# Tokens of each 512 sorted modulo 4 on the attention side of a hybrid decoder layer

## The diff under test

Within each 512 tokens the place n = 128 r + i now holds token 4 i + r. x is loaded in that order, and so hT, q, v, the attention gate and the attention sums are in it. Keys are written back into token order when they leave PSUM, the recurrent inputs too, and the attention result when it is normalised. The values stored are in dilation-4 order, so that V2 is there at once and V1 is read back from DRAM. The items of a pair run in the order 2, 3, 0, 1, 4. The denominators of kinds 2, 3 and 4 are one matmul of 512 columns per head instead of 4 or 16. The mask has four 128-column parts and is loaded by GpSimd's queue, converted to bf16 on the way, after the last q or k transpose.

```diff
+def in_order(ap):
+    return view(ap, [[1, 128], [128, 4]])
...
-        items = [(c, j, k) ... for k in range(5) if not (c == 0 and k == 3)]
+        items = [(c, j, k) ... for k in (2, 3, 0, 1, 4) if not (c == 0 and k == 3)]
...
# s_specs: kinds 0, 1
-                    out.append((KT[rows, j, 128 * kb:128 * kb + 128], QT[rows, j, 128 * qb:128 * qb + 128], ...))
+                    out.append((K[:, 128 * kb:128 * kb + 128], view(Q[:, 32 * u:32 * u + 1], [[128, 4], [1, 32]]), ...))
# kinds 2, 3
-                    out.append((KT[rows, j, 512 * ck + r:512 * (ck + 1):4], QT[rows, j, 512 * c + r:512 * (c + 1):4], ...))
+                    out.append((K[:, 512 * ck + r:512 * (ck + 1):4], Q[:, 128 * r:128 * r + 128], ...))
# kind 4
-                    out.append((KT[rows, j, r:S:16], QT[rows, j, 512 * c + r:512 * (c + 1):16], ...))
+                    q0 = 128 * (r % 4) + r // 4
+                    out.append((K[:, r:S:16], Q[:, q0:q0 + 125:4], ...))
...
# pv_specs: kinds 0, 1
-                    mm.append((bank(bN, 128 * u, 128 * u + 128, r0, r1), V1[:, kb, h, :], ..., "N"))
-                mm.append((bank(bD, lo, 512, r0, r1), ones64, Pt[pt][:, a, lo:512], "D"))
+                    mm.append((view(N[:, 32 * u:32 * u + 1], [[128, 4], [1, 32]]), V1[:, 4 * c + u - kind, h, :], ..., "N"))
+                mm.append((view(Dn[:, 32 * u0:32 * u0 + 1], [[32, len(us)], [128, 4], [1, 32]]), ones64, P[:, 128 * u0:512], "D"))
# kinds 2, 3
-                    mm.append((bank(bN, r, 512, r0, r1)[:, ::4], V2[:, 4 * ck + r, h, :], ..., "N"))
-                    mm.append((bank(bD, r, 512, r0, r1)[:, ::4], ones64, Pt[pt][:, a, 128 * r:128 * r + 128], "D"))
+                    mm.append((N[:, 128 * r:128 * r + 128], V2[:, 4 * (c - (kind - 2)) + r, h, :], ..., "N"))
+                mm.append((Dn, ones64, P, "D"))
# kind 4
-                    mm.append((bank(bN, r, 512, r0, r1)[:, ::16], V3[:, r, h, :], ..., "N"))
-                    mm.append((bank(bD, r, 512, r0, r1)[:, ::16], ones64, Pt[pt][:, a, 32 * r:32 * r + 32], "D"))
+                    q0 = 128 * (r % 4) + r // 4
+                    mm.append((N[:, q0:q0 + 125:4], V3[:, r, h, :], P[:, 32 * r:32 * r + 32], "N"))
+                mm.append((view(Dn[:, 0:1], [[1, 4], [128, 4], [4, 32]]), ones64, P, "D"))
...
-                sp.dma_start(out=xs[blk % 4], in_=x_d[blk * 128:(blk + 1) * 128, :])
+                sp.dma_start(out=xs[blk % 4], in_=x_d[512 * c + r:512 * (c + 1):4, :])
...
-            sp.dma_start(out=vscr_d.rearrange("(b p) e -> p b e", p=128), in_=V1...)
+            sp.dma_start(out=vscr_d.rearrange("(n i r) e -> i n (r e)", n=4, r=4), in_=V2...)
-            sp.dma_start(out=V2..., in_=vscr_d.rearrange("(n i r) e -> i n (r e)", n=4, r=4))
+            sp.dma_start(out=V1..., in_=vscr_d.rearrange("(b p) e -> p b e", p=128))
...
+            pool.wait_ge(sem("t_qT"), len(QK))
+            pool.dma_start(out=maskT, in_=mask_d).then_inc(sem("ld_mask"), 16)
...
-                if i == 2:
-                    pe.wait_ge(sem("ld_v2"), 16)
+                if i == 1:
+                    pe.wait_ge(sem("ld_v1"), 16)
...
-                act.activation(out=X[:, 4:516], in_=pbank(s, 0), func=AF.Copy)
+                act.activation(out=X[:, 4:516].rearrange("p (i r) -> p i r", r=4), in_=in_order(pbank(s, 0)), func=AF.Copy)
-                act.activation(out=SGA[s % 3], in_=pbank(s, 1), func=AF.Silu)
+                act.activation(out=SGA[s % 3].rearrange("p (i r) -> p i r", r=4), in_=in_order(pbank(s, 1)), func=AF.Silu)
...
-                act.activation(out=(QT if kind == "q" else KT)[:, :, blk * 128:(blk + 1) * 128], ...)
+                act.activation(out=QT[:, :, blk * 128:(blk + 1) * 128] if kind == "q" else KT[:, :, 512 * c + r:512 * (c + 1):4], ...)
...
-                    dve.scalar_tensor_tensor(out=yT[:, 4 + jj, c * 512:(c + 1) * 512], in0=YB4[jj], ..., in1=RB, ...)
+                    dve.scalar_tensor_tensor(out=yT[:, 4 + jj, c * 512:(c + 1) * 512].rearrange("p (i r) -> p i r", r=4), in0=in_order(YB4[jj]), ..., in1=in_order(RB), ...)
```

More of the change, by code:

```diff
@@ L73, in build_program @@
     wbd_d = nc.dram_tensor("wbd", [128, 8 * 128], F32, kind="ExternalInput").ap()
-    mask_d = nc.dram_tensor("maskT", [128, 256], F32, kind="ExternalInput").ap()
+    mask_d = nc.dram_tensor("maskT", [128, 512], F32, kind="ExternalInput").ap()
     vscr_d = nc.dram_tensor("vscr", [S, 512], BF16, kind="Internal").ap()
@@ L106, in build_program @@
         o_gn = alloc(D)
-        o_mask = alloc(128)
         o_ones64 = alloc(32)
@@ L116, in build_program @@
         gn_bc = f32v(o_gn, D)
-        maskT = b16v(o_mask, 256)
         ones64 = b16v(o_ones64, 64)
@@ L161, in build_program @@
         KT = b16v(o_KT, 4 * S).rearrange("p (j t) -> p j t", j=4)
-        V1 = b16v(o_V, NB * 512).rearrange("p (b h m) -> p b h m", b=NB, h=8)
+        V2 = b16v(o_V, NB * 512).rearrange("p (b h m) -> p b h m", b=NB, h=8)
         sgb = b16v(o_sgb, 4 * S).rearrange("p (j t) -> p j t", j=4)
@@ L184, in build_program @@
         o_ident32 = o_yT
-        o_mask32 = o_yT + 128
         o_ang = o_yT + 128 + 256
         ident32 = f32v(o_ident32, 128)
-        mask32 = f32v(o_mask32, 256)
         posi = big[:, o_ang + 2048:o_ang + 2048 + NB].bitcast(I32)
@@ L195, in build_program @@
         sinS3 = sinS.rearrange("p (b f) -> p b f", b=NB)
-        V2 = b16v(o_WX, NB * 512).rearrange("p (b h m) -> p b h m", b=NB, h=8)
+        V1 = b16v(o_WX, NB * 512).rearrange("p (b h m) -> p b h m", b=NB, h=8)
         V3 = b16v(o_hT, NB * 512).rearrange("p (b h m) -> p b h m", b=NB, h=8)
@@ L216, in build_program @@
         RB = f32v(o_RB, 512)
-        TRI_LE = maskT[:, 0:128]
-        TRI_GE = maskT[:, 128:256]
+        maskT = b16v(o_t + 3328, 512)
+        MASK = {k: maskT[:, 128 * n:128 * n + 128] for k, n in ((0, 0), (1, 1), (2, 2), (3, 3), (4, 2))}
         o_xs5 = o_QT
@@ L276, in transpose_read @@
             return [("a_qk", u[1] + 1)]
-        items = [(c, j, k) for c in range(4) for j in range(4) for k in range(5) if not (c == 0 and k == 3)]
+        items = [(c, j, k) for c in range(4) for j in range(4) for k in (2, 3, 0, 1, 4) if not (c == 0 and k == 3)]
         NI = len(items)
@@ L284, in s_specs @@
             rows = slice(a * 64, (a + 1) * 64)
+            K, Q = KT[rows, j, :], QT[rows, j, 512 * c:512 * c + 512]
             out = []
@@ L287, in s_specs @@
                 for u in range(4):
-                    qb = 4 * c + u
-                    kb = qb - kind
+                    kb = 4 * c + u - kind
                     if kb < 0:
                         continue
-                    out.append((KT[rows, j, 128 * kb:128 * kb + 128], QT[rows, j, 128 * qb:128 * qb + 128], 128 * u, 128 * u + 128))
+                    out.append((K[:, 128 * kb:128 * kb + 128], view(Q[:, 32 * u:32 * u + 1], [[128, 4], [1, 32]]), 128 * u, 128 * u + 128))
             elif kind in (2, 3):
@@ L295, in s_specs @@
                 for r in range(4):
-                    out.append((KT[rows, j, 512 * ck + r:512 * (ck + 1):4], QT[rows, j, 512 * c + r:512 * (c + 1):4],
-                                128 * r, 128 * r + 128))
+                    out.append((K[:, 512 * ck + r:512 * (ck + 1):4], Q[:, 128 * r:128 * r + 128], 128 * r, 128 * r + 128))
             else:
                 for r in range(16):
-                    out.append((KT[rows, j, r:S:16], QT[rows, j, 512 * c + r:512 * (c + 1):16], 32 * r, 32 * r + 32))
+                    q0 = 128 * (r % 4) + r // 4
+                    out.append((K[:, r:S:16], Q[:, q0:q0 + 125:4], 32 * r, 32 * r + 32))
             return out
@@ L305, in pv_specs @@
             r0, r1 = a * 64, (a + 1) * 64
+            N, Dn = bank(bN, 0, 512, r0, r1), bank(bD, 0, 512, r0, r1)
+            P = Pt[pt][:, a, :]
             mm = []
@@ L308, in pv_specs @@
                 us = [u for u in range(4) if 4 * c + u - kind >= 0]
+                u0 = us[0]
                 for u in us:
-                    kb = 4 * c + u - kind
-                    mm.append((bank(bN, 128 * u, 128 * u + 128, r0, r1), V1[:, kb, h, :], Pt[pt][:, a, 128 * u:128 * u + 128], "N"))
-                lo = 128 * us[0]
-                mm.append((bank(bD, lo, 512, r0, r1), ones64, Pt[pt][:, a, lo:512], "D"))
+                    mm.append((view(N[:, 32 * u:32 * u + 1], [[128, 4], [1, 32]]), V1[:, 4 * c + u - kind, h, :], P[:, 128 * u:128 * u + 128], "N"))
+                mm.append((view(Dn[:, 32 * u0:32 * u0 + 1], [[32, len(us)], [128, 4], [1, 32]]), ones64, P[:, 128 * u0:512], "D"))
             elif kind in (2, 3):
-                ck = c - (kind - 2)
                 for r in range(4):
-                    mm.append((bank(bN, r, 512, r0, r1)[:, ::4], V2[:, 4 * ck + r, h, :], Pt[pt][:, a, 128 * r:128 * r + 128], "N"))
-                    mm.append((bank(bD, r, 512, r0, r1)[:, ::4], ones64, Pt[pt][:, a, 128 * r:128 * r + 128], "D"))
```

(54 more changed lines are left out.)

## What the kernel has to compute

```python
# x (8, 2048, 1024) f32; D_REC = D_ATT = 512; 8 heads of 64; patterns (window, dilation)
DILATED_PATTERNS = ((128, 1), (512, 4), (2048, 16))
h = rms_norm(x, norm_pre) * (1.0 + scale) + shift          # shift, scale, gate from c
xa, ga, q, k, v, gb = jnp.split(h @ w_in, SPLIT_IDX, axis=-1)
ya = rms_norm(rg_lru(causal_depthwise_conv(xa)) * silu(ga), norm_rec)   # scan over time
qh, kh = rotary(heads(q)) * 64 ** -0.5, rotary(heads(k))
outs, lses = zip(*[dilated_attention(qh, kh, vh, w, d) for (w, d) in DILATED_PATTERNS])
att = einsum('pbhs,pbhsd->bhsd', softmax(lses over patterns), outs)
yb = rms_norm(att * silu(gb), norm_att)
x = x + gate * rms_norm(concatenate([ya, yb]) @ w_out, norm_post)
```

## The kernel as it stood

| what | us |
|---|---|
| time, median of 3 (lowest, highest) | 517.85 (516.7, 519.38) |
| time of the profiled execution, its span on core 7 | 517.62, 516.1 |
| spans of the 8 cores | 509.9 to 516.1 |
| busy over the span: TensorE matmul, VectorE, ScalarE, GpSimd | 406.8, 368.8, 358.7, 59.5 |
| value matmuls of attention (L654), 1784 | 73.9 |
| score matmuls of attention (L622), 984 | 51.6 |
| exponentials (L886), 76 | 75.3 |
| mask products (L1171), 76 | 67.4 |

### Profiler output for the unedited kernel

The page is one execution under the profiler, slowest core; times in us unless marked ns, Lnnn a source line. Parts: engine busy times, 40 slices in busy tenths (PEclk is TensorE's granted clock), DMA queues, the critical chain, the costliest instruction groups (busy, mean ns, idle before and its releaser), DMA issues.

```text
span 516.1 us, 11744 instructions; the slowest of 8 cores (509.9 to 516.1 us)
## 1 busy us (share of the span) xinstructions
PE 406.8 (79%) x4244; PEld 221.0 (43%) x4244; DVE 368.8 (71%) x509; ACT 358.7 (70%) x558; POOL 59.5 (12%) x76
## 2 busy tenths in 40 slices
PE   0025789868788985988898795488999999997994
PEld 0025334333333332433343333366777777643441
DVE  1486756496587798988899563796777778467676
ACT  3111398969878977767868868786788878655552
POOL 1021000000000000000000000043342544400000
PEclk9999999979979997999999876688999999998999
DMA  8999952050020291203620027055000000356885
GB/s 235 333 312 223 205 133 81 0 164 1 8 75 3 85 165 37 81 1 83 161 43 3 0 65 262 1 79 89 4 3 3 4 3 4 125 173 184 302 314 210
DMA packets 15784, 54.95 MB, mean 106 GB/s; under 512 B 1648, under 2 KB 3824, under 8 KB 14064
## 3 DMA queue, kind: packets, MB, share of 16 engines
q1 hardware_dynamic: 12960, 45.81, 27.7%
q0 software_dynamic: 2768, 8.39, 10.1%
HBM read 52.10 MB, written 10.49 MB: 121 GB/s over the span
## 4 chain that ended last, share of the span: by engine, by line
PE 40%; ACT 19%; DVE 17%; issue 11%; DMA 11%; POOL 1%; SPq 1%; DVEq 1%; ACTq 0%; POOLq 0%
DMA big<-x 11%; PE ps L654 10%; PE ps L692 9%; PE ps L622 7%; PE ps L530 5%; PE ps L511 4%; DVE big L1077 3%; PE ps L525 2%; ACT L776 2%; DVE big L1107 2%; ACT big L886 2%; DVE big L1109 2%; ACT big L776 2%; DVE big L1073 2%; ACT big L712 2%
## 5 line engine op out<-in xcount | busy, mean ns | idle before, releaser
L530 PE MATMUL ps<-big 128*128 128x512 bf16 x384 | 91.6, 389 | 9.3 <-DVE big L1109 9.2
L886 ACT ACTIVATE big<-ps 128x1024 bf16<-128x1024 f32 x76 | 75.3, 1017 | 13.2 <-PE ps L622 12.5
L1171 DVE TENSOR_TENSOR big<-big 128x1024 bf16<-128x1024 bf16 x76 | 67.4, 918 | 23.4 <-ACT big L886 22.6
L654 PE MATMUL ps<-big 128*64 128x32 bf16 (+2 forms) x1784 | 73.9, 245 | 1.9 <-issue 1.5
L511 PE MATMUL ps<-big 128*128 128x512 bf16 x256 | 65.2, 411 | 9.7 <-DVE big L1109 5.4
L622 PE MATMUL ps<-big 64*128 64x32 bf16 (+1 forms) x984 | 51.6, 251 | 14.0 <-ACT big L886 10.3
L530 PEld LDWEIGHTS ps<-big 128*128 128x128 bf16 x384 | 37.2, 100 | 54.5 <-issue 16.1
L692 PE MATMUL ps<-big 128*128 128x512 bf16 x256 | 57.7, 387 | 3.5 <-DVE big L1225 3.5
L654 PEld LDWEIGHTS ps<-big 128*64 128x64 bf16 x1784 | 53.3, 124 | 13.6 <-issue 10.0
L511 PEld LDWEIGHTS ps<-big 128*128 128x128 bf16 x256 | 25.2, 104 | 55.8 <-issue 34.1
L622 PEld LDWEIGHTS ps<-big 64*128 64x128 bf16 x984 | 35.4, 136 | 31.1 <-issue 30.4
(11 more groups left out here) (118 smaller groups left out, 626.0 us busy)
## 6 DMA issues: line engine op xcount, KB each, us to landing
big<-x SPq DMA_DIRECT2D x32, 512.0 KB, 6.6
big<-w_ada SPq DMA_DIRECT2D x8, 1024.0 KB, 19.9
out<-big SPq DMA_DIRECT2D x15, 512.0 KB, 3.4
big<-w_att POOLq DMA_DIRECT2D x4, 1024.0 KB, 14.2
big<-w_ada SPq DMA_DIRECT2D x8, 512.0 KB, 4.5
big<-vscr SPq DMA_DIRECT2D x2, 2048.0 KB, 10.2
big<-w_lru POOLq DMA_DIRECT2D x8, 256.0 KB, 28.0
vscr<-big SPq DMA_DIRECT2D x1, 2048.0 KB, 12.2
```

Of the source, the lines that this page charges most:

```text
L530: ins = pe.matmul(o, lhsT=hT[:, kc, i * 128:(i + 1) * 128], rhs=W_[:, kc, :], start=(kc == 0), stop=(kc == 7))
L654: ins = pe.matmul(of, lhsT=lh, rhs=rh, start=fresh[what, a], stop=False, skip_group_check=True)
L886: act.activation(out=Pt[pt], in_=view(ps[:, sb_ * 512:sb_ * 512 + 1], [[512, 2], [1, 512]]), func=AF.Exp, scale=0.125).then_inc(sem("a_e"), 1)
L1171: dve.tensor_tensor(out=pv, in0=pv, in1=mview, op=ALU.mult).then_inc(sem("v_p"), 1)
```

## Measured

Run time went up by 2.3%.

The changed kernel takes 530.15 us (median of 4, 529.51 to 531.25) against 518.25 us before: a ratio of 1.0234, 95% interval 1.0200 to 1.0267. It is slower by 2.3%, where 507 us was forecast. The profiled execution took 531.25 us, its slowest core's span is 529.7 us. Executions in which the cores of one die ran at a lower clock than the others are left out of all ratios and stage lengths, but not of the median times given with the experiments; where leaving them out moves such a median by more than 0.1 us, both are given.

A forecast was written before the change was run, and what follows sets the result against it. The prediction took TensorE to bound attention's pairs of 7.2 us, with ScalarE bounding them after the change. Gains of 10 and perhaps 2 us, against costs of 1 to 2, gave 517.85 - 10.5, about 507 us, range 501 to 515.

The forecast's parts named there:

- The gain in attention: Attention stage: 0.8 us a pair over 12 pairs, 10 us, and perhaps 2 us from the first four pairs.
- the first four pairs: Attention pairs running among the recurrent group's tail, partly at a low clock: perhaps 2 us gained.
- The dilation-4 value groups: TensorE in attention: 16 matmuls in 1.06 us become like 10 in 0.63; two groups per pair, -0.86 us.
- Neighbour groups with runs of 32: TensorE in attention: neighbour patterns read and write runs of 32, taken as free.
- The dilation-4 scores: TensorE in attention: 0.64 us, contiguous query but keys still strided; about -0.1 us each.
- The dilation-16 value group: TensorE in attention: loses 30 of its 64 matmuls (1.20 us); estimated at -0.3 us.
- A pair of 6.4 us set by ScalarE: Attention: TensorE falls to 5.9 us a pair, so ScalarE sets it, 6.1 us busy, 6.4 with waits.
- what stands against the gain: Costs of value load in 1 KB pieces, late mask, and TensorE idling more with less clock: 1 to 2 us.
- the way to slower: Projection stage: strided PSUM evacuations at 1.5 times put 14 us on ScalarE; time near 521 us; slower, chance 0.06.
- The third item: TensorE idles more and may be granted less clock; part of a joint cost of 1 to 2 us.
- The late mask and the value load in 1 KB pieces: Mask through GpSimd's queue and value load: two of three costs set at 1 to 2 us together.

## Looking back

### Why the prediction was wrong

Main cause. 507 us was forecast, and the kernel became slower, 530.15 against 518.25. The change makes two engines work on strided data outside the matmuls, and this cost more than the matmuls gained. "Strided" means that neighbouring elements of an operand do not lie side by side. The normalisation of the attention result on VectorE went from 746 to 1336 ns for each of 16 operations; with it alone put back the kernel took 517.46 us instead of 530.15. The write of the transposed keys on ScalarE went from 0.59 to about 1.33 us for each of 16; with it alone put back it took 522.75 us. With both put back it took 511.88 us, 6.5 us faster than before the change. And the kernel before, given nothing of the change but the strided normalisation, took 537.0 us.

**The gain in attention was right, in part by luck.** The forecast was 10 us from 12 pairs and 2 from the first four, because TensorE, busy for 15.00 of 15 us, bounds a pair of 7.2 us. With the contiguous normalisation the stage took 123.2 us instead of 133.0, a gain of 9.8: 3.1 to 3.2 us from one chunk's end to the next (medians of the cores), which is the 0.8 us a pair of the forecast, and 1.4 in the first four pairs. The terms inside were off and partly cancel:

- The dilation-4 value groups, -0.43 us each by their make-up: 1.06 to 0.63 us, as forecast.
- Neighbour groups with runs of 32 taken as free: 0.63 us before and after, as forecast.
- The dilation-4 scores, -0.1 us each for a contiguous query: 0.64 to 0.42, so -0.22. Strided keys, the side that TensorE loads first, cost at most 0.02 us against the 0.40 of the neighbour scores.
- The dilation-16 value group, -0.3 us: 1.20 to 1.13, so -0.07, though 30 of 64 matmuls are gone.
- A pair of 6.4 us set by ScalarE: 6.03 us in the middle of a chunk, with ScalarE busy for 5.94 and TensorE for 5.89 us, the latter being the 5.9 forecast for it. But at a chunk's end TensorE waits for GpSimd's result before the matmuls of the sum of squares, 1.26 us where it was 0.26, which takes part of that back.

**The step that failed** is the list of what stands against the gain: "the value load with pieces of 1 KB, the mask that now arrives late through GpSimd's queue, and a TensorE that idles more", 1 to 2 us. The normalisation was not in it at all: a term put at nothing without a reason. Nor was the keys' write, which stood only in the way to slower. The four normalisations of a chunk take 4.90 us in a row instead of 2.74, they stand in VectorE's order ahead of the masks, the values then wait 2.2 us, and TensorE runs at half clock for the rest of the pair. A chunk took 31.3 instead of 27.4 us on the slowest cores and some 31 instead of 27.4 at the median, and the output stage, which holds the last four of them, 64.0 instead of 61.2. That is 12.7 us of the time, and the keys' write 7.4, against a list of 1 to 2. The third item was therefore right in its engine but not in its trigger: with the contiguous normalisation TensorE also idled (27.34 of 30 us busy), and its granted clock in that stretch was 1.00.

**The way to slower was half right.** It named ScalarE's 48 evacuations of PSUM in the projection stage, at 1.5 times their time. The 32 of the recurrent inputs, which read PSUM with a step of 128 elements and write contiguously, kept their time (597 and 590 ns at the median, before and after). The 16 of the keys, which write SBUF with a step of 4 bf16 elements, went to 2.2 times. Here it was the strided write that cost, and not the strided read. That put 11.2 us on ScalarE and 5.8 on the projection stage, and the chance of 0.06 given to slower was far too low for a change that touches the operands of 64 operations on ScalarE and VectorE with no row that showed the price of one.

**What was left out:** loading every fourth row of x. It moved TensorE's modulation columns from 43.0 to 45.5 us, and with the load put back they started at 42.7. Its worth in the end time could not be separated from the spread of the runs. The late mask and the value load in 1 KB pieces, which the forecast did count, were not tried alone; but the first mask product came 1.1 us after the first exponential before and after the change, and the value matmuls show no wait for that load, so no cost of them is seen.

The normalisation took 1.336 us for 512 columns, with two sources of 4-byte words stepped by 128. The Trainium skill, "Vector Engine (DVE) Microarchitecture Reference", section "Measured stream behaviour on trn2", says that a port keeps its full rate, 1.05 ns per column, only while consecutive elements come in runs of at least two adjacent 4-byte words. For two sources stepped at every element it has 1.75 ns (steps of 72 and 152 words) and 2.5 ns (24 words), and no step of 128; for 512 columns these give about 0.9 and 1.3 us, estimates from that page. The trace agrees that the step costs, but lies at the dearer of the two, not at the one nearer in step. The keys' write, stepped by 4, took 2.2 times as long as the contiguous one. The Trainium skill, "SBUF — State Buffer", section "Door 1: The DMA port swizzle", says that bf16 may be stepped by up to 8 elements for free; here the measurement decides.

### What to carry to other kernels

When the order of data changes, price every operation that reads or writes across the two orders, by engine and by side (read or write, PSUM or SBUF), not only those that the change is about; the same 512 elements took 0.6 or 1.3 us. Then look at where such an operation stands in its engine's order: four of them in front of the next items' masks cost 3.4 to 3.9 us a chunk for 2.2 us more work, since TensorE mostly ran at half clock after the wait. Of the three kinds of operation that bring data back into token order, only one was free here, ScalarE's read of PSUM with a contiguous write.

### What the runs showed of the hardware

- A ScalarE read of 128x512 f32 from PSUM with a step of 128 elements costs nothing: 597 ns either way. A ScalarE write of bf16 to SBUF with a step of 4 elements: about 1.33 us instead of 0.59.
- Matmul outputs and moving operands in runs of 32 elements: ten matmuls in 0.63 us, as with contiguous ones.
- Merging 16 denominator matmuls of 32 columns into one of 512 per head, with the numerators' outputs stepped by 4 instead of 16 elements, saved 0.07 us of 1.20.
- A VectorE SCALAR_TENSOR_TENSOR on 128x512 with both f32 sources stepped by 128 elements: 1336 ns, against 746 with contiguous ones.
- A wait of TensorE of 1.5 to 2.3 us at a chunk's end was followed by groups at half clock (ten matmuls in 1.06 us, not 0.63) on all eight cores of the changed kernel; in the kernel before with the strided normalisation, where the wait is 2.1 to 2.4 us, that held at 22 of 24 such places, and at the other two the clock stayed. Waits of 1.26, 0.25, 0.39 and 0.22 us at a chunk's end with the contiguous normalisation went without a fall at the place shown, and with one at another place, on core 1 of the same run.
